# Convolution taps read from the projection's PSUM banks, and gate sums moved to another bank

## The chip, the cores and the metric

The kernel runs on all 8 cores of one Trainium2 chip, each with its own stream of instructions for five engines: TensorE (matmuls; PE in the profile, its weight loads PEld), VectorE (DVE), ScalarE (ACT), GpSimd (POOL) and SyncE (SP, which here only issues DMAs). The time is the device time of the slowest core in microseconds (us); smaller is better. Every core runs the same program: it works through the whole sequence up to its own 256 rows (shorter histories are padded with zeros) and writes its own 256 rows, so all cores have the same work.

## The reference, cut to what matters

One decoder layer: a mixer of gated DeltaNet heads beside short-convolution channels, then cross-attention into 256 memory rows, then a SwiGLU feed-forward. The change touches the first stage of the mixer, where keys, values and queries come from a projection, a causal convolution over four rows and a SiLU:

```
x: (1, 2048, 1024)   w_in: (1024, 3592)   conv_qkv_w: (4, 1536)
proj = rms_norm(x) @ w_in
qkv, z, a, b, sc_b, sc_c, sc_h = split(proj)
qkv = silu(causal_depthwise_conv(qkv, conv_qkv_w))      # 4 taps per channel
q, k, v = split(qkv); q, k = l2norm(q), l2norm(k)        # 4 heads of 128
g = -exp(a_log) * softplus(a + dt_bias);  beta = sigmoid(b)
gc = cumsum(g) within a chunk;  g_last = gc[-1]          # the "gate sums"
o = gated_delta_rule_chunked(q, k, v, g, beta)
```

All matrices are float32. The kernel computes its large products as three float32r matmuls each, from a high part and a low part of both operands.

## The kernel before, in words

The sequence is cut into 8 blocks of 256 rows (2 chunks of 128). The program is written as periods p = -3 to 7 of 17 slots each (`SLOTS`, `FIRST_PERIOD`), and each engine's stream is this double loop (from L1029 for PE, L1474 for ACT, L1668 for POOL, L1969 for DVE, L580 for SP). In period p the rows of block p+3 are normed and transposed, block p+2 is projected and convolved, block p+1 gets its decay matrices, block p has its triangular matrices inverted, and the chunks of block p-1 go through the recurrence (`chain`). Engines run in the order that is written down; they meet by semaphores alone.

Projection (`project`, L695): a block has 8 units of 128 channels (4 of keys, 4 of values), two slots each: unit u stands in slots 2u and 2u+1, half of its 24 matmuls in each. A unit's product has 260 columns (256 rows and a halo of 4 from the block before) and goes to PSUM bank u % 2, so two banks, 0 and 1, take turns. Counted through all blocks, unit i is number u of block b with i = 8b + u, and 64 to 67 are the units of the core's own queries, which are filled in at slots 0, 1, 3 and 4 of period 6 (`FILL`); units of the short convolution (`U_SC`) follow them in the same two banks.

Convolution: in slot 2u+1 ACT (`conv_copy`, L1249) reads the bank twice. The first pass (L1262) writes the first tap times the product into the destination tile (k_t, v_t or q_t) and adds 1 to `conv_first`; the second (L1264) copies all 260 columns to one of two SBUF tiles, `conv_in`, and adds 1 to `cin_ready`. Before these ACT waits until the convolution two units earlier is done (`conv_done`), as that used the same `conv_in`. In slot 2u+2 DVE (`convolve`, L1776) adds the other three taps from `conv_in`, each a multiply-add over 128x256 into the destination (L1786), the last of which adds 1 to `conv_done`. PE may write unit i into its bank when `cin_ready` says that unit i-2 has been copied (L706).

Around it, on DVE in the same period: the rows of the triangular inverses (`tri_rows_step`, slots 0 to 3, L1881 and L1885), the recurrence's `resid` (slot 1, L1798) and `state` (L1808), norm factors and rows (`norm_rows`, slots 3 and 9, L1716), low parts of the transposed rows (`norm_low`, L1722), and in the first periods the low parts of 8 weight units (`first_low`, L1689). PE's transposes of normed rows stand in slots 6, 9, 11 and 13 (`transposes`, L641). After the inverses SP sends them out and back by DMA (slots 4 and 5), and PE's first matmuls of the next levels (L811, slot 8) wait for this DMA. From period 5 on POOL makes low parts of weight units (`low`, L1633), in four pieces of 256 columns up to unit `U_XV`; that is so before and after.

Gate sums (`gate_step`, slot 15): PE makes two products of 8 columns into columns 264 to 280 of bank 0 (L690, L692), behind the product of unit 6; DVE copies them out (L1771, L1772). The bank `B_X` (6) holds in turn the gate columns of slot 0 (L672, L674), their transposes (L680) and the row transposes of half 0.

## Time and profile before

| what | us |
|---|---|
| three timed runs | 801.75, 807.11, 841.27 |
| their median | 807.11 |
| the profiled execution, device time | 807.33 |
| its span, slowest core (core 4) | 805.3 |
| spans of the 8 cores | 790.2 to 805.3 |
| busy on that execution's page: PE / DVE / ACT / POOL | 757.1 / 409.9 / 455.7 / 328.0 |

The profile shows one execution, core by core. Times in rows are microseconds from the start of the slowest core's span. About 2 us of the device time lie outside the span. The periods of the double loop can be told in the trace by their `L811` matmuls, 43.4 us apart in periods 1 to 4; period 5 begins near 309 us, period 6 near 358, and the loop has ended by about 485; the rest is output projection, attention and feed-forward. A core's clock row ("PEclk") is the share of full speed that TensorE was granted: 1.00 is 2.4 GHz and 0.50 is 1.2 GHz.

### The profile page before, as it was taken

What the parts mean: (1) busy time and instruction counts of PE and PEld (TensorE: products, weight loads), DVE (VectorE), ACT (ScalarE), POOL (GpSimd) and SP (SyncE); (2) the same over time, 40 slices, a digit from 0 to 9 for tenths busy, and PEclk for the clock granted to TensorE, in tenths of its full rate; (3) what the DMA queues carried; (4) which work ended last, traced back from release to release, by engine and by line L of the source; (5) the groups of instructions that cost most, each with busy time, mean ns of one, the idle gap of its engine ahead of it and who ended that gap; (6) DMA issues with size and microseconds to landing.
All of it is one profiled execution on the core that took longest, in us unless ns stands there. A gap on an engine that the chain in (4) does not pass through costs nothing.

```text
span 804.6 us, 17403 instructions; the slowest of 8 cores (790.2 to 805.3 us)
## 1 busy us (share of the span) xinstructions
PE 757.1 (94%) x6984; PEld 704.2 (88%) x6984; DVE 409.9 (51%) x1115; ACT 455.7 (57%) x981; POOL 328.0 (41%) x220
## 2 busy tenths in 40 slices
PE   6889989999999999898999999899979999999995
PEld 3889889999999998897898879889858999999994
DVE  4858786978788887969363522433332011010012
ACT  5657757677676767675573743454444344444443
POOL 1000000000000000436657665766346888888882
PEclk9999989999999999999999999999998999999999
DMA  7521232223223143565556454365163666656631
GB/s 211 151 85 55 59 77 48 64 61 61 64 38 87 22 91 76 137 186 111 153 140 176 134 169 117 105 186 150 58 190 124 184 183 187 183 186 188 187 119 53
DMA packets 70417, 97.63 MB, mean 121 GB/s; under 512 B 38017, under 2 KB 48577, under 8 KB 70338
## 3 DMA queue, kind: packets, MB, share of 16 engines
q1 hardware_dynamic: 70338, 96.53, 43.8%
q8 instruction: 55, 0.90, 0.5%
q14 instruction: 24, 0.20, 0.1%
HBM read 89.67 MB, written 6.85 MB: 120 GB/s over the span
## 4 chain that ended last, share of the span: by engine, by line
PE 72%; DVE 15%; ACT 5%; DMA 4%; issue 3%; SPq 1%; POOL 0%; DVEq 0%; ACTq 0%; POOLq 0%
PE PS L637 18%; PE PS L638 18%; PE PS L639 18%; DVE k_t L1786 3%; DVE tri_terms L1881 2%; PE PS L656 2%; DVE inv L1885 2%; DMA quad<-inv 2%; PE PS L817 2%; PE PS L790 2%; PE PS L740 1%; PE PS L725 1%; DVE x_in L1716 1%; PE PS L839 1%; PE PS L756 1%
## 5 line engine op out<-in xcount | busy, mean ns | idle before, releaser
L1642 POOL TENSOR_TENSOR w_lo<-w_raw,w_hi 128x1024 fp32r<-128x1024 f32 (+1 forms) x192 | 318.6, 1683 | 208.5 <-ACT w_hi L1201 208.5
L637 PE MATMUL PS<-xt_hi,w_hi 128*128 128x260 f32 (+1 forms) x704 | 212.2, 301 | 2.4 <-issue 1.5
L638 PE MATMUL PS<-xt_lo,w_hi 128*128 128x260 f32 (+1 forms) x704 | 202.0, 287 | 0.0
L639 PE MATMUL PS<-xt_hi,w_lo 128*128 128x260 f32 (+1 forms) x704 | 202.0, 287 | 0.0
L1201 ACT ACTIVATE w_hi<-w_raw 128x1024 fp32r<-128x1024 f32 x134 | 137.8, 1051 | 7.5 <-DMA w_raw<-in_w_units 7.3
L637 PEld LDWEIGHTS PS<-xt_hi,w_hi 128*128 128x128 f32 x704 | 136.4, 194 | 3.7 <-issue 2.9
L638 PEld LDWEIGHTS PS<-xt_lo,w_hi 128*128 128x128 f32 x704 | 136.3, 194 | 1.6 <-issue 1.6
L639 PEld LDWEIGHTS PS<-xt_hi,w_lo 128*128 128x128 f32 x704 | 136.1, 193 | 0.0
L637 PE MATMUL PS<-mt_hi,w_hi 128*128 128x256 f32 x416 | 118.8, 286 | 1.7 <-DVE mt_lo L1722 1.1
L638 PE MATMUL PS<-mt_lo,w_hi 128*128 128x256 f32 x416 | 118.4, 285 | 0.0
L639 PE MATMUL PS<-mt_hi,w_lo 128*128 128x256 f32 x416 | 118.3, 284 | 0.0
L1653 POOL CAST xt_hi<-xt_hi 128x32 fp32r<-128x32 f32 x7 | 1.5, 209 | 238.7 <-PE PS L639 238.3
L2125 DVE TENSOR_TENSOR ff_act<-ff_act,PS 128x256 f32<-128x256 f32 x22 | 9.3, 422 | 154.6 <-PE PS L639 154.6
L637 PEld LDWEIGHTS PS<-mt_hi,w_hi 128*128 128x128 f32 x416 | 80.4, 193 | 3.1 <-issue 2.3
L638 PEld LDWEIGHTS PS<-mt_lo,w_hi 128*128 128x128 f32 x416 | 80.4, 193 | 0.8
L639 PEld LDWEIGHTS PS<-mt_hi,w_lo 128*128 128x128 f32 x416 | 80.4, 193 | 0.0
L1786 DVE SCALAR_TENSOR_TENSOR v_t<-conv_in,cw,v_t 128x256 f32<-128x256 f32 x96 | 46.9, 489 | 16.7 <-ACT conv_in L1264 14.4
L1786 DVE SCALAR_TENSOR_TENSOR k_t<-conv_in,cw,k_t 128x256 f32<-128x256 f32 x96 | 47.3, 492 | 8.2 <-ACT conv_in L1264 5.9
L1606 ACT ACTIVATE ff_act<-PS 128x256 f32<-128x256 f32 x22 | 8.4, 384 | 59.8 <-PE PS L639 59.8
L656 PE MATMUL PS<-ctab,x_in 128*128 128x128 f32 x144 | 22.6, 283 | 15.8 <-DVE x_in L1716 8.8
L1262 ACT ACTIVATE v_t<-PS,cw 128x256 f32<-128x256 f32 x32 | 15.2, 476 | 37.0 <-PE PS L639 36.8
L1614 ACT ACTIVATE ff_hi<-ff_act 128x256 fp32r<-128x256 f32 x22 | 9.2, 417 | 45.3 <-DVE ff_act L2125 45.3
(254 smaller groups left out, 1435.7 us busy)
## 6 DMA issues: line engine op xcount, KB each, us to landing
w_raw<-in_w_units SPq DMA_DIRECT2D x134, 512.0 KB, 3.7
x_in<-in_x SPq DMA_DIRECT2D x16, 512.0 KB, 4.8
z_mat<-rows SPq DMA_DIRECT2D x8, 512.0 KB, 5.7
tri<-a_mat SPq DMA_DIRECT2D x16, 256.0 KB, 2.8
inv<-x_mat SPq DMA_DIRECT2D x2, 512.0 KB, 6.1
tri<-tri SPq DMA_DIRECT2D x32, 32.0 KB, 3.1
quad<-inv SPq DMA_DIRECT2D x32, 32.0 KB, 2.8
x_in<-in_mem SPq DMA_DIRECT2D x2, 512.0 KB, 6.6
```

The lines of the kernel that those rows point to most:

```text
L637: nc.tensor.matmul(dst, a_hi, b_hi, start=first, stop=False)
L638: nc.tensor.matmul(dst, a_hi, b_lo, start=False, stop=False)
L639: return nc.tensor.matmul(dst, a_lo, b_hi, start=False, stop=last)
L656: last = nc.tensor.transpose(turned(n, half)[:, i, :], src[:, k * P:(k + 1) * P], const("ident"))
L790: last = nc.tensor.matmul(heads(make_bank("gram", n % CPB))[:, hd, :], kc, kc, start=True, stop=True)
L817: last = nc.tensor.matmul(level_cols(c, hd)[first, cols], a[second, c, hd, first], right, start=True, stop=True)
L1201: act.activation(w_hi[s][:, :], w_raw[s][:, :], ACT.Copy).then_inc(S["w_hi"], 1)
L1262: act.activation(dst, PS[:, bank, first:first + BLK], ACT.Copy, scale=tap(0))\
L1642: last = pool.tensor_tensor(w_lo[s][:, cs], w_raw[s][:, cs], w_hi[s][:, cs].bitcast(f32), ALU.subtract)
L1786: dve.scalar_tensor_tensor(dst, src[:, at:at + BLK], tap(j), dst, ALU.mult, ALU.add)\
L1881: dve.scalar_tensor_tensor(terms, tri_rows[:, i:i + 1, 0:i + 1].broadcast_to([P, HALF_TRI, i + 1]), -1.0, inv_cols[:, :, 0:i + 1], ALU.mul ...
L1885: dve.tensor_reduce(inv_cols[:, :, i], terms, AX.X, ALU.add).then_inc(S["tri_step"], 1)
```

## The change

The copy to `conv_in` and the tiles themselves go. DVE's three taps read the product in its PSUM bank. PE waits with unit i until the convolution of unit i-2 is done (`conv_done`) instead of copied, here and at the query units and the first two units of the short convolution. ACT no longer waits for `conv_done` before the first tap. The gate sums go to columns 0 to 16 of bank `B_X`; for that they wait until DVE has made the low part of the row transposes' third half (slot 11), and the next block's gate columns wait for the copies of the sums (`gl`) in place of `sum`; the first unit of a block no longer waits for `gl`. The number of matmuls is the same.

```diff
-        conv_in = [sb(f"conv_in{i}", [P, COLS], at=conv_at + i * 1056) for i in range(2)]
...
-        GC_COLS, GL_COLS, ROW_COLS = 264, 272, 128
+        ROW_COLS = 128
...
# tensor, gate_step, slot 0
-                            pe.wait_ge(S["gate_dve"], (b - 1) * GATE_STEPS + GATE["sum"])
+                            pe.wait_ge(S["gate_dve"], (b - 1) * GATE_STEPS + GATE["gl"])
...
# tensor, gate_step, slot 15
-                        pe.wait_ge(S["cin_ready"], 2 * NH * b + 2 * NH - 1)
+                        pe.wait_ge(S["xt_lo"], half_no(CPB * (b + 1) + CPB - 1, 0))
                         w = CPB * NH
-                        nc.tensor.matmul(PS[:, 0, GC_COLS:GC_COLS + w], const("upto"), g_blk("g", b),
-                                         start=True, stop=True)
-                        nc.tensor.matmul(PS[:, 0, GL_COLS:GL_COLS + w], const("ones"), g_blk("g", b),
+                        nc.tensor.matmul(PS[:, B_X, 0:w], const("upto"), g_blk("g", b), start=True, stop=True)
+                        nc.tensor.matmul(PS[:, B_X, w:2 * w], const("ones"), g_blk("g", b),
                                          start=True, stop=True).then_inc(S["gc_full"], 1)
...
# tensor, project
                         elif u == 0:
                             pe.wait_ge(S["halo_ready"], 2 * (b + 1))
-                            pe.wait_ge(S["gate_dve"], (b - 1) * GATE_STEPS + GATE["gl"])
                         if i >= 2:
-                            pe.wait_ge(S["cin_ready"], i - 1)
+                            pe.wait_ge(S["conv_done"], i - 1)
...
# tensor, fill_unit
-                        pe.wait_ge(S["cin_ready"], 2 * NH * NBLK + v - U_Q - 1)
-                        if v == U_Q:
-                            pe.wait_ge(S["gate_dve"], LAST * GATE_STEPS + GATE["gl"])
+                        pe.wait_ge(S["conv_done"], 2 * NH * NBLK + v - U_Q - 1)
                         own_columns(v, v % 2)
...
-                            pe.wait_ge(S["cin_ready"], 2 * NH * NBLK + NH + v - U_SC - 1)
+                            pe.wait_ge(S["conv_done"], 2 * NH * NBLK + NH + v - U_SC - 1)
...
# scalar, conv_copy
                     act.wait_ge(S["prod"], i + 1)
-                    if i >= 2:
-                        act.wait_ge(S["conv_done"], i - 1)
...
                         .then_inc(S["conv_first"], 1)
-                    act.activation(conv_in[i % 2][:, :], PS[:, bank, 0:COLS], ACT.Copy)\
-                        .then_inc(S["cin_ready"], 1)
...
# vector, gate_step, slot 15
-                        dve.tensor_copy(g["gc"], PS[:, 0, GC_COLS:GC_COLS + w]).then_inc(S["gate_dve"], 1)
-                        dve.tensor_copy(g["t0"], PS[:, 0, GL_COLS:GL_COLS + w]).then_inc(S["gate_dve"], 1)
+                        dve.tensor_copy(g["gc"], PS[:, B_X, 0:w]).then_inc(S["gate_dve"], 1)
+                        dve.tensor_copy(g["t0"], PS[:, B_X, w:2 * w]).then_inc(S["gate_dve"], 1)
...
# vector, convolve
-                    dve.wait_ge(S["cin_ready"], i + 1)
                     dve.wait_ge(S["conv_first"], i + 1)
                     dst, tap = conv_tile(i)
-                    src = conv_in[i % 2]
+                    src = PS[:, i % 2, 0:COLS]
                     for j in (1, 2, 3):
```

## Rows read from the trace of the kernel before

**Rows 1.** Section 1 of the page: busy us (share) xinstructions of each engine

```profile
PE 757.1 (94%) x6984; PEld 704.2 (88%) x6984; DVE 409.9 (51%) x1115; ACT 455.7 (57%) x981; POOL 328.0 (41%) x220
```

**Rows 2.** Windows: one period, busy us and instructions of each engine, PEclk, DMA, GB/s

```profile
222.20:265.60 43.40, 43.27 (x547) 41.67 (x546) 36.11 (x115) 30.66 (x84) 0.36 (x2) 1.00 0.27 58
```

**Rows 3.** Groups by line and form: DVE, ACT (busy us, mean ns | idle before)

```profile
L1786 DVE SCALAR_TENSOR_TENSOR k_t<-conv_in,cw,k_t 128x256 f32<-128x256 f32 x96 | 47.2, 492 | 8.2 <-ACT conv_in L1264 5.9
...
L1798 DVE SCALAR_TENSOR_TENSOR resid<-PS,gate_w,v_beta 128x128 f32<-128x128 f32 x64 | 18.0, 344 | 24.4 <-PE PS L725 24.3
...
L1881 DVE SCALAR_TENSOR_TENSOR tri_terms<-tri,inv 128x128 f32<-128x128 f32 x8 | 2.4, 305 | 0.3
...
L1943 DVE SCALAR_TENSOR_TENSOR sc_acc<-sc_u,scw,PS 128x256 f32<-128x256 f32 x4 | 1.9, 481 | 0.1
...
L1264 ACT ACTIVATE conv_in<-PS 128x260 f32<-128x260 f32 x68 | 26.7, 392 | 0.0
```

**Rows 4.** Timeline of period 3 (start, us, what, idle before), and L811 one period earlier

```profile
231.10 1.52 DVE L1786 SCALAR_TENSOR_TENSOR k_t<-conv_in,cw,k_t 128x256 f32<-128x256 f32 x3
...
232.12 0.36 PE L637 MATMUL PS<-xt_hi,w_hi 128*128 128x260 f32 x1
...
236.27 0.23 PEld L811 LDWEIGHTS PS<-quad,a_mat 32*32 32x32 f32 x18 [0.34 <-DMA quad<-inv]
...
192.89 0.28 PE L811 MATMUL PS<-quad,a_mat 32*32 32x16 f32 x12 [0.95 <-DMA quad<-inv]
```

**Rows 5.** Timeline of period -2, the first block's units 3 to 5

```profile
33.03 1.52 DVE L1786 SCALAR_TENSOR_TENSOR k_t<-conv_in,cw,k_t 128x256 f32<-128x256 f32 x3
...
32.51 0.36 PE L637 MATMUL PS<-xt_hi,w_hi 128*128 128x260 f32 x1
...
36.31 1.06 ACT L1201 ACTIVATE w_hi<-w_raw 128x1024 fp32r<-128x1024 f32 x1
...
37.64 1.22 DVE L1689 TENSOR_TENSOR w_lo<-w_raw,w_hi 128x1024 fp32r<-128x1024 f32 x1
...
41.49 1.28 DVE L1716 SCALAR_TENSOR_TENSOR x_in<-x_in,stat_r,gain 128x1024 f32<-128x1024 f32 x1
...
42.83 0.38 PE L656 MATMUL PS<-ctab,x_in 128*128 128x128 f32 x1 [2.45 <-DVE x_in L1716]
```

**Rows 6.** Timeline of period 0, units 17 and 19

```profile
102.81 1.52 DVE L1786 SCALAR_TENSOR_TENSOR k_t<-conv_in,cw,k_t 128x256 f32<-128x256 f32 x3
...
103.04 0.63 PE L656 MATMUL PS<-ctab,x_in 128*128 128x128 f32 x4 [3.14 <-DVE gate_ab L1737]
...
103.42 0.37 PE L637 MATMUL PS<-xt_hi,w_hi 128*128 128x260 f32 x1
```

**Rows 7.** Timeline of period 5, units 57 and 59

```profile
321.58 2.40 DVE L1786 SCALAR_TENSOR_TENSOR k_t<-conv_in,cw,k_t 128x256 f32<-128x256 f32 x3
...
322.19 0.37 PE L637 MATMUL PS<-xt_hi,w_hi 128*128 128x260 f32 x1
...
338.59 0.66 PE L656 MATMUL PS<-ctab,x_in 128*128 128x128 f32 x4 [1.73 <-DVE x_in L1716]
```

**Rows 8.** Timeline of period 6: queries' units, POOL beside them

```profile
360.23 2.27 DVE L1786 SCALAR_TENSOR_TENSOR q_t<-conv_in,cw,q_t 128x256 f32<-128x256 f32 x3
...
360.62 5.95 POOL L1642 TENSOR_TENSOR w_lo<-w_raw,w_hi 128x256 fp32r<-128x256 f32 x8 [9.21 <-ACT w_hi L1201]
...
365.51 1.13 DVE L1798 SCALAR_TENSOR_TENSOR resid<-PS,gate_w,v_beta 128x128 f32<-128x128 f32 x4
...
371.08 0.28 PE L637 MATMUL PS<-xt_hi,w_hi 128*128 128x260 f32 x1
...
373.02 4.49 DVE L1786 SCALAR_TENSOR_TENSOR q_t<-conv_in,cw,q_t 128x256 f32<-128x256 f32 x6
...
382.00 0.30 PE L811 MATMUL PS<-quad,a_mat 32*32 32x16 f32 x8 [4.11 <-DMA quad<-inv]
```

**Rows 9.** Windows, PE alone, behind the idle time of 103.04 (PEclk, DMA, GB/s last)

```profile
104.40:107.80 3.40, 3.40 (x18) 0.50 0.39 75
```

More of the change, by code:

```diff
@@ L293, in block_kernel @@
                      "ab_full abt_ready abt_full gate_dve gate_act gc_full "
-                     "cin_ready conv_first halo_ready conv_step conv_done silu_done "
+                     "conv_first halo_ready conv_step conv_done silu_done "
                      "kt_full vt_full vb_ready ksq_ready kss_ready kln_ready krn_ready klb_ready "
```

## The prediction

> **What bounds the kernel now.** I read the page first. TensorE is busy 757.1 of 804.6 us, DVE and ACT about half [rows 1], so what ACT does less of is worth something only where TensorE waits for ACT. Then the same by period: in a steady period of 43.4 us TensorE is busy 43.27 us, DVE 36.11, ACT 30.66 [rows 2]. There the bound is TensorE's own queue; a new wait on it is paid unless an older wait behind it shrinks. Idle time of TensorE that could shrink lies in few places: 2.45 us in the first block, 3.14 in period 0, 1.73 in period 5, 4.11 in period 6 [rows 5 to 8], and before the matmuls that wait for the inverses' DMA 0.95 us in period 2 but at most 0.34 in the other steady ones [rows 4]. Last I set, for each of the 68 convolution units, the end of the third tap beside the start of the unit two later in the timeline, because that is the pair that the change ties together.
>
> **What goes: the copies.** 68 copies at 392 ns, 26.7 us of ACT [rows 3]. In steady periods they lie beside a TensorE that is full, so they bring nothing. Where DVE waits for the copy (its idle time before the taps [rows 3]) a convolution can begin 0.39 us earlier.
>
> **What is added: the bank is held through the taps.** Before, unit i needed its bank copied; now it needs three taps of about 0.5 us that stand in DVE's queue behind whatever DVE does in that slot. Behind the held unit in TensorE's queue stand the rest of the unit, the next transposes of rows, and the matmuls on the inverses; ACT and DVE wait for those. A wait on DVE ends 0.06 us after the end of the DVE row: the rows' scaling begins at 41.49 and takes 1.28, TensorE's transposes begin at 42.83 [rows 5]. I use that 0.06 throughout. In the trace of before, 18 of the 68 units begin ahead of the time at which their bank's taps end; the other 50 have reserve. Most of the 18 fall together, so each block has to be followed for itself.
>
> *First block (period -2).* The taps of unit 1 end at 33.03 + 1.52 = 34.55; unit 3 began at 32.51 [rows 5]. So unit 3 is 34.55 + 0.06 - 32.51 = 2.10 late, and with it ACT's read of its product, behind which ACT makes the high part of weight unit 7: 36.31 + 2.10 - 0.39 (no copy) = 38.02, done 1.06 later at 39.08. DVE's low part, at 37.64 before, is then 1.44 late, and all of DVE behind it, up to the scaled rows for which TensorE already waited 2.45 us [rows 5]. So the stalls of units 2 to 5 eat that idle time, but the rows arrive 1.44 later: **+1.44**. Bounds: 0 (if DVE keeps its order of arrival) and 2.10 (all of unit 3's stall).
>
> *Period -1.* Some taps are late by up to a steady period's amount or twice that, and ACT's queue ahead of the gate columns is 0.39 shorter: between -0.4 and +0.6; taken as 0.
>
> *Period 0.* DVE starts late here, behind the inverses' DMA. Unit 18's stall ends inside the 3.14 us for which TensorE waits anyway. The taps of unit 17 end at 102.81 + 1.52 = 104.33, unit 19 began at 103.42 [rows 6]: 0.91 + 0.06 = **+0.97**, with no idle time behind it.
>
> *Periods 1 to 4.* One unit a period is late. In period 3 the taps of unit 41 end at 231.10 + 1.52 = 232.62, and unit 43 began at 232.12: 0.50 + 0.06 = 0.56 [rows 4]; in the other three periods the same pair is late by as much within 0.02. DVE is busy without a break from the recurrence to these taps, so a later TensorE doesn't make them later, and the next units then have reserve. The wait recurs every period, since both sides count from the same matmul of the period. What absorbs it is the wait for the inverses' DMA: 0.95 in period 2 takes it all [rows 4]; in the others I count nothing (at most 0.34). So 3 x 0.56 = **+1.68**, between 1.0 and 4 x 0.56 = 2.24.
>
> *What a tap costs from PSUM.* The trace has no tap that reads PSUM. Nearest: a multiply-add with one input in PSUM, 128 columns wide, takes 344 ns (L1798), the widest one from SBUF alone 305 (L1881): 39 ns more. At 256 columns, L1943 with one PSUM input takes 481, a tap from SBUF 492: 11 less [rows 3]. I take 0, as the second pair has the tap's own shape, and keep 39 ns as the upper end: 0.12 a convolution, two convolutions on each of seven blocks' paths, 1.6 us.
> The Trainium skill ("VectorE: DVE Perf Modes", the section on the TRN2 errata) has VectorE's fixed cost at 58 cycles from SBUF and 120 from PSUM. Its 62 cycles are an estimated 65 ns a tap, 2.7 us by the same count, and the sum would be 812.6; the 481 against 492 does not bear it out for this shape.
>
> *Beside POOL (periods 5 and 6).* From 320 us on POOL makes low parts, and taps with both inputs in SBUF stretch: 2.40 for three at 321.58, 2.27 at 360.23 instead of 1.52 [rows 7, 8]. In the same stretch the four `resid` operations, one input in PSUM, keep their speed (1.13 us at 365.51 while POOL works from 360.62 to 366.57 [rows 8], 4 x 344 ns with the usual overlap). The new taps have that form, so I take 1.52 for them.
> Period 5: unit 58's stall ends in idle time, as in period 0. Unit 59 is late by 321.58 + 1.52 + 0.06 - 322.19 = 0.97. But DVE is 2.40 - 1.52 = 0.88 earlier at the scaled rows, for which TensorE waited 1.73 from 336.86 to 338.59 [rows 7]. Now TensorE comes at 336.86 + 0.97 = 337.83 and the rows at 337.71: **-0.76**. With POOL still in the way it would be 336.86 + 1.85 = 338.71, +0.12.
> Period 6: the taps at 360.23 lie between the inverse's rows, whose DMA ends TensorE's 4.11 us of waiting at 382.00; 2.27 - 1.52 = 0.75 less: **-0.75**. The first unit of the short convolution is held longest (it began at 371.08; its bank is free at 373.02 - 0.75 + 1.52 + 0.06 = 373.85), but from its start to the wait TensorE had 377.89 - 371.08 = 6.81 us of work, which now ends at 380.66, ahead of 381.25 [rows 8]: hidden. With POOL in the way: bank free at 373.02 + 2.25 + 0.06 = 375.33, work ends at 382.14, +0.14.
>
> *Gate sums.* The same two matmuls and copies. Their new wait is for a low part of slot 11, and the copies awaited by the next gate columns have half a unit of projection between; 0, and what it could cost is within the steps above.
>
> **Sum.** 1.44 + 0 + 0.97 + 1.68 - 0.76 - 0.75 = +2.6 us on the profiled execution's own 807.33 (its span of 805.3 and 2 us around it), which is 0.2 above the median of the runs: **809.9 us**, no change that a measurement of this kernel could tell (about 2%, 16 us).
>
> **Rivals.**
> 1. *The clock.* After the 3.14 us of idle time at 103 TensorE was granted half its speed (1.2 instead of 2.4 GHz) for 3.4 us [rows 9], so some 1.7 us of work were lost; the like follows the 2.45 us in the first block, the idle time in period 5 and that of period 6. The change cuts these pauses in two or three parts with matmuls between. If three of the falls don't happen: 809.9 - 5.1 = 804.8. For it: steady periods with pauses under 1 us keep full speed [rows 2, 4]. Against: the parts stay near each other.
> 2. *Taps dearer, POOL still in the way.* +1.6 and, by the alternatives above, +1.77: 813.3. For it, the 39 ns; against it, `resid` beside POOL [rows 3, 8].
> 3. *Every late bank is paid in full* (slower than before). Place: the transposes in slots 6, 9, 11 and 13, which stand behind the held unit; DVE's low parts of rows wait for them ahead of the next taps. If a held unit makes the next taps as late as itself, each of the 18 late units (from 0.1 to the 4.2 us of 371.08 against 373.02 + 4.49 / 2 = 375.27 [rows 8]) costs what it is late: together 25.1 + 18 x 0.06 = 26.2, 833.5 us. It decides where DVE waits for TensorE between two convolutions. Against: the late taps follow DVE's own work without a break, and idle time of 2.45, 3.14 and 4.11 us lies right behind most of them.
> 4. *It pays*: gains in periods 5 and 6 and the clock together with no start-up cost, 803; over 2% would need 16 us, more than the idle time that is left there.
>
> **Chances.** Forecast 0.56, clock 0.16, dearer taps 0.18, paid in full 0.06, pays 0.04. The unknown terms reach from 0 - 0.4 + 0.97 + 1.0 - 1.5 = about 0 to 2.1 + 0.6 + 0.97 + 2.24 + 0.26 + 1.6 = 7.8; with the falls of the clock below and the spread of equal runs (801.75 to 807.33) on both sides, 801 to 817. Faster by over 2% 0.03, within 0.91, slower 0.06.
>
> **What would show it.** Right: TensorE waits for the taps (L637 released by DVE's tap line) once in each of periods 1 to 4 by 0.5 to 0.7 us, for about 15 us over all blocks, while the waits for scaled rows and for the inverses' DMA shrink; taps of 480 to 490 ns also from 320 to 380 us; L811 still 43 to 44.5 us apart. Wrong: taps near 525 ns, several units held per steady period, L811 more than 45 us apart, or fewer stretches at half clock than before.

## The result, and the profile after

The changed kernel takes 819.47 us (median of 4 runs, 818.82 to 822.19) beside 806.25 (4 runs, 801.75 to 841.27) of the kernel before: 1.0207 times as long, 95% interval 1.0178 to 1.0235. Forecast were 809.9 us and a range of 801 to 817, so the result is slower than forecast and outside the range. (Some executions of any of these kernels are disturbed, with a mean clock down to 0.81 on the cores of a die; runs over 836 us are left out of the medians from here on.)

The first view to open with eight cores is the list of spans and mean granted clocks, here of the profiled execution (819.52 us):

```profile
core 0: 817.6 us, clock 0.946
core 1: 815.2 us, clock 0.948
core 2: 792.9 us, clock 0.988
core 3: 796.9 us, clock 0.984
core 4: 801.0 us, clock 0.985
core 5: 795.8 us, clock 0.985
core 6: 815.8 us, clock 0.948
core 7: 816.8 us, clock 0.948
```

Four cores are as fast as the kernel before (790.2 to 805.3), four are 20 us later at a lower clock. All four executions look like this: cores 0, 1, 6 and 7 in two of them, 2 to 5 in the other two. The windows of the feed-forward stage (us, busy us of TensorE, its weight loads, DVE, ACT, POOL with instructions, then PEclk, DMA share, GB/s) show it on one core of each kind:

```profile
core 0: us, PE busy (x) PEld busy (x) DVE busy (x) ACT busy (x) POOL busy (x), PEclk, DMA share, GB/s
620.00:770.00 150.00, 150.00 (x949) 141.92 (x948) 13.11 (x31) 56.18 (x78) 112.06 (x48) 0.81 0.53 165
...
core 2: us, PE busy (x) PEld busy (x) DVE busy (x) ACT busy (x) POOL busy (x), PEclk, DMA share, GB/s
620.00:770.00 150.00, 150.00 (x1067) 141.62 (x1066) 14.38 (x34) 63.83 (x88) 127.17 (x54) 1.00 0.59 181
```

Both cores are busy through all 150 us, with the same instructions, but core 0 gets through 949 matmuls and core 2 through 1067: 11% fewer, at a granted clock of 0.8125. By the trace's clock record that stretch runs from 611.4 and 611.2 us for 160.9 us on cores 0 and 1 and from 610.7 and 610.9 for 161.3 on 6 and 7; 161 x 0.11 = 18 us, which is about the distance of the four (means of 816.4 and 796.7 us). It is neither of the two levels, 1.2 and 2.4 GHz, of the prediction [rows 9], and the profiled execution of the kernel before has none of it. No line of the change runs in this stage.

Ahead of it the profile after answers to the rows of before. Section 1 of the page [rows 1], then groups by line and form [rows 3]:

```profile
PE 774.1 (95%) x6984; PEld 719.6 (88%) x6984; DVE 404.8 (50%) x1115; ACT 439.1 (54%) x913; POOL 324.5 (40%) x220
```

```profile
L636 PE MATMUL PS<-xt_hi,w_hi 128*128 128x260 f32 x640 | 192.3, 300 | 12.0 <-DVE k_t L1776 9.2 <-DVE q_t L1776 2.7
...
L1776 DVE SCALAR_TENSOR_TENSOR k_t<-PS,cw,k_t 128x256 f32<-128x256 f32 x96 | 46.2, 481 | 7.9 <-ACT k_t L1255 5.7
L1776 DVE SCALAR_TENSOR_TENSOR v_t<-PS,cw,v_t 128x256 f32<-128x256 f32 x96 | 45.8, 477 | 12.9 <-ACT v_t L1255 10.5
...
L1776 DVE SCALAR_TENSOR_TENSOR q_t<-PS,cw,q_t 128x256 f32<-128x256 f32 x12 | 5.7, 481 | 0.3
```

ACT has its 68 copies fewer (981 to 913 instructions, 16.6 us), taps from PSUM take 477 to 481 ns, also beside POOL (the q_t group), and TensorE waits 11.9 us for taps. Taps from SBUF took 492 [rows 3], but that mean has taps of period 5 in it that lie beside POOL; the part-wise version below, which has SBUF taps up to period 3 alone, shows 479 to 483. Nearly all of the waiting for taps replaces older waits, as TensorE's waits show (us in total, times, longest):

```profile
PE PS L636 <- DVE k_t L1776: 9.2, 11, 2.1
...
PE PS L655 <- DVE x_in L1707: 3.8, 4, 2.3
PE PS L636 <- DVE q_t L1776: 2.7, 1, 2.7
PE PS L808 <- DMA quad<-inv: 2.1, 2, 1.1
```

Scaled rows cost 8.1 us on the slowest core before and 3.8 here, gate rows 7.3 and 1.1, inverses' DMA 5.1 and 2.1. In the timeline the held units of periods 3 and 6 (start, us, idle before) answer to [rows 4, 8]:

```profile
232.75 1.51 DVE L1776 SCALAR_TENSOR_TENSOR k_t<-PS,cw,k_t 128x256 f32<-128x256 f32 x3
...
234.41 0.36 PE L636 MATMUL PS<-xt_hi,w_hi 128*128 128x260 f32 x1 [0.38 <-DVE k_t L1776]
...
368.45 2.94 DVE L1776 SCALAR_TENSOR_TENSOR q_t<-PS,cw,q_t 128x256 f32<-128x256 f32 x6
...
370.02 0.46 PE L636 MATMUL PS<-xt_hi,w_hi 128*128 128x260 f32 x1 [2.71 <-DVE q_t L1776]
```

One unit of the steady period waits 0.38 us for taps that end at 234.26. In period 6 six taps take 2.94 us instead of 4.49, and TensorE waits there for 2.71 us, ahead of the matmuls before which it waited 4.11 us for the inverse's DMA; that wait is gone on this core (0.33 us of it is left on core 4).

### The profile page after: what moved, and what is told of

Read it like the earlier page. It is cut to its first block, busy times and chain, and to the rows that moved or that the text cites. A ratio compares the mean times of both kernels' runs of the same rounds, so it can differ in the third digit from the quotient of the medians.

```text
span 817.6 us, 17204 instructions; the slowest of 8 cores (792.9 to 817.6 us)
## 1 busy us (share of the span) xinstructions
PE 774.1 (95%) x6984; PEld 719.6 (88%) x6984; DVE 404.8 (50%) x1115; ACT 439.1 (54%) x913; POOL 324.5 (40%) x220
## 4 chain that ended last, share of the span: by engine, by line
PE 75%; DVE 16%; ACT 4%; issue 2%; DMA 1%; POOL 0%; SPq 0%; DVEq 0%; ACTq 0%; POOLq 0%
PE PS L636 20%; PE PS L638 19%; PE PS L637 19%; DVE k_t L1776 3%; DVE tri_terms L1871 2%; DVE inv L1875 2%; PE PS L655 2%; DVE x_in L1707 2%; PE PS L787 2%; PE PS L814 2%; PE PS L722 1%; PE PS L753 1%; PE PS L836 1%; PE PS L737 1%; DVE resid L1788 1%
## 5 line engine op out<-in xcount | busy, mean ns | idle before, releaser
L636 PE MATMUL PS<-mt_hi,w_hi 128*128 128x256 f32 x416 | 124.6, 299 | 1.7 <-DVE mt_lo L1713 1.1
L638 PE MATMUL PS<-mt_hi,w_lo 128*128 128x256 f32 x416 | 124.0, 298 | 0.0
L636 PEld LDWEIGHTS PS<-mt_hi,w_hi 128*128 128x128 f32 x416 | 88.0, 212 | 3.2 <-issue 2.3
L637 PEld LDWEIGHTS PS<-mt_lo,w_hi 128*128 128x128 f32 x416 | 88.1, 212 | 0.9
L638 PEld LDWEIGHTS PS<-mt_hi,w_lo 128*128 128x128 f32 x416 | 87.9, 211 | 0.0
L1776 DVE SCALAR_TENSOR_TENSOR v_t<-PS,cw,v_t 128x256 f32<-128x256 f32 x96 | 45.8, 477 | 12.9 <-ACT v_t L1255 10.5
L1776 DVE SCALAR_TENSOR_TENSOR k_t<-PS,cw,k_t 128x256 f32<-128x256 f32 x96 | 46.2, 481 | 7.9 <-ACT k_t L1255 5.7
L636 PE MATMUL PS<-w_hi,ff_hi 128*128 128x512 f32 x88 | 37.4, 425 | 0.2 <-issue 0.2
L637 PE MATMUL PS<-w_lo,ff_hi 128*128 128x512 f32 x88 | 37.4, 425 | 0.0
L638 PE MATMUL PS<-w_hi,ff_lo 128*128 128x512 f32 x88 | 37.2, 423 | 0.0
```

The source lines that it names most:

```text
L636: nc.tensor.matmul(dst, a_hi, b_hi, start=first, stop=False)
L637: nc.tensor.matmul(dst, a_hi, b_lo, start=False, stop=False)
L638: return nc.tensor.matmul(dst, a_lo, b_hi, start=False, stop=last)
L1776: dve.scalar_tensor_tensor(dst, src[:, at:at + BLK], tap(j), dst, ALU.mult, ALU.add)\
```

## The experiments

Three theories stood at the start. A: the change brings the 0.8125 stretch on. B: the stretch belongs to the chip or the occasion. C: the held banks cost the 13 us. C is already hard to keep, with four cores at 793 to 801 us. The runs were made on five chips, called P to T here; times are compared on one chip only, each with runs of the kernel before beside it.

### Chip P: both kernels again, and the change's two parts

The kernel before, unchanged.

> The kernel before, unchanged, as control. Theory A (the 0.8125 stretch in the feed-forward stage is brought on by the change): its time stays at 802 to 808 us and no core has a stretch granted 0.8125 there. Theory B (the stretch belongs to the chip or the occasion, whatever the kernel): cores with such a stretch of some 160 us appear here too, in some execution, and with it times of 819 to 822 us. Theory C (held banks cost the time): as in A, and nothing said of clocks.

The changed kernel, unchanged.

> The changed kernel again. Theory A: about 819 us, with four cores at 0.8125 from about 611 us for some 161 us and the other four ending at 793 to 801 us. Theory B: either that, or with no such stretch some 797 to 803 us, as chance has it, independent of the kernel. Theory C: 819 us also on cores without a lowered clock, which the cores at 793 to 801 us already speak against.

Gate sums alone moved; copies and SBUF taps as before:

```diff
-pe.wait_ge(S["cin_ready"], 2 * NH * b + 2 * NH - 1)
+pe.wait_ge(S["xt_lo"], half_no(CPB * (b + 1) + CPB - 1, 0))
-nc.tensor.matmul(PS[:, 0, GC_COLS:GC_COLS + w], const("upto"), g_blk("g", b),
+nc.tensor.matmul(PS[:, B_X, 0:w], const("upto"), g_blk("g", b),
...
```

> The kernel before with the gate sums alone moved to the row transposes' bank; copies and taps as before. The step of the prediction: 0 +-1 us, so 802 to 808 us on a control of 806. Theory A with the gate sums as the part that brings the stretch on: 819 us with four cores at 0.8125. Theory A with the convolution as that part: no such stretch, 802 to 808 us.

The convolution alone; gate sums stay in bank 0, which then waits for the taps:

```diff
-pe.wait_ge(S["cin_ready"], i - 1)
+pe.wait_ge(S["conv_done"], i - 1)
...
-src = conv_in[i % 2]
+src = PS[:, i % 2, 0:COLS]
```

> The kernel before with the taps reading PSUM and the copies gone, the gate sums in their old bank. Theory A with the convolution as the part that brings the stretch on: about 819 us, four cores at 0.8125 from about 611 us, the other four at 793 to 803 us. If the gate sums are needed for it: 800 to 808 us without the stretch. Theory C: 819 us without it.

Medians: the kernel before 823.6 (12 runs; 14 others of it on this chip 826.6, ratio 0.9989, 0.9956 to 1.0022), changed 828.4 (8), gate sums alone 828.6 (8), convolution alone 828.3 (9). So the kernel before also loses its 805 us here. Its spans and clocks:

```profile
core 0: 814.9 us, clock 0.944
...
core 2: 808.0 us, clock 0.959
...
core 4: 819.6 us, clock 0.932
...
core 7: 819.0 us, clock 0.939
```

All eight cores show 0.8125 in the feed-forward stage: cores 0 to 3 in pieces of 15.1 us, cores 4 to 7 in one of 154 to 183 us (6 and 7 with a short one ahead). A piece begins within 0.3 us, each core counted from its own start, on both cores of a pair (0 and 1, 2 and 3, 4 and 5, 6 and 7). Cores 0 and 4 of the kernel before, in the window shown above for the changed one:

```profile
620.00:770.00 150.00, 150.00 (x990) 141.40 (x989) 13.98 (x33) 60.27 (x83) 117.24 (x50) 0.89 0.57 174
...
620.00:770.00 150.00, 150.00 (x947) 141.83 (x947) 13.16 (x32) 56.48 (x79) 111.50 (x48) 0.81 0.55 165
```

That refutes A in its plain form: the stretch needs no change. The gate sums alone, which hardly change a period (below), are as late as the full change here, and two sets of the kernel before are 3 us apart, so 5 us between kernels on this chip say little.

### Chip Q: the stretch comes and goes

The changed kernel again.

> The changed kernel once more, with the kernel before beside it. Theory A (the changed kernel brings the 0.8125 stretch on where the kernel before does not): where before stands at 802 to 808 us, this stands at 819 again, with four cores at 0.8125 for some 161 us. Theory B (the stretch belongs to the chip or the occasion): both show it or both don't, and the two stand within 5 us of each other. Under both, the stage ahead of the feed-forward one is unchanged: first group of period 0 to 4 later than before by 1 to 2.5 us in all, made up again by periods 5 and 6.

Copies and SBUF taps kept for the 48 units up to period 3, PSUM taps behind them:

```diff
+if i < COPIED:
+    act.activation(conv_in[i % 2][:, :], PS[:, bank, 0:COLS], ACT.Copy).then_inc(S["cin_ready"], 1)
...
+src = conv_in[i % 2] if i < COPIED else PS[:, i % 2, 0:COLS]
```

> The changed kernel, but with the ACT copies and the taps from SBUF for the units up to period 3 (48 units), PSUM taps from period 4 on. If the held banks cost 1.3 us ahead of period 0 and some 2.3 us in periods 0 to 3, and the gain of 0.9 to 2.7 us in periods 5 and 6 comes from the late units alone: steady periods of 43.3 to 43.4 us as before, periods 5 and 6 at 51.5 and 54.5 to 55.5 us as after, and 2 to 3 us less to period 7 than either kernel. If the early gain in ACT time is what makes periods 5 and 6 shorter: 52.5 and 56.8 us there, as before. The time follows only if the 0.8125 stretches are alike.

Feed-forward weights zero, instructions the same:

```diff
-act.activation(w_hi[s][:, :], w_raw[s][:, :], ACT.Copy).then_inc(S["w_hi"], 1)
+act.activation(w_hi[s][:, :], w_raw[s][:, :], ACT.Copy, scale=0.0 if v >= U_FF else 1.0)\
+    .then_inc(S["w_hi"], 1)
...
-last = pool.tensor_tensor(w_lo[s][:, cs], w_raw[s][:, cs], w_hi[s][:, cs].bitcast(f32),
+high_cols = w_hi[s][:, cs].bitcast(f32)
+last = pool.tensor_tensor(w_lo[s][:, cs], high_cols if v >= U_FF else w_raw[s][:, cs], high_cols,
                           ALU.subtract)
```

> The changed kernel with the feed-forward weights turned to zero while their halves are made (ACT scales the high half by 0, GpSimd subtracts the high half from itself): the same instructions, the feed-forward products left out of the output. If the 0.8125 stretch is set by what the multipliers draw: none in the feed-forward stage on any core, which then takes 192 to 194 us on each, and some 800 us in all. If it is set by the count of matmuls or by the occasion: as the changed kernel beside it.

A dead ACT copy behind each first tap:

```diff
+act.activation(conv_in[i % 2][:, 0:BLK].rearrange("p (c k) -> p c k", c=CPB),
+               const("ident").unsqueeze(1).broadcast_to([P, CPB, P]), ACT.Copy)\
+    .then_inc(S["cin_ready"], 1)
...
```

> The changed kernel with a dead ACT copy (ident twice, 256 columns, into the old buffer, read by nobody) behind each first tap, so that ACT has its 68 copies again while taps read PSUM. If the shorter periods 5 and 6 come from ACT's freed 27 us: they go back to 52.5 and 56.8 us. If they come from taps that GpSimd no longer slows: 51.5 and 54.5 to 55.5 us stay. Steady periods 43.8 us either way, up to 44.3 if ACT's first taps get late.

The kernel before stands at 804.4 us in the median of its 14 runs that show no stretch. The changed kernel gave 804.19 once, without a stretch, and 816.99, 820.09 and 821.08 with it. With zero products none of 8 executions shows it, on any core, at 804.1 us: 0.9985 times the kernel before (0.9956 to 1.0013). Core 2 of its profiled execution, in the window in which core 0 of the changed kernel above stood at 0.81:

```profile
620.00:770.00 150.00, 150.00 (x1065) 141.50 (x1064) 14.41 (x34) 64.37 (x89) 99.95 (x54) 1.00 0.62 187
```

1065 matmuls, as many as on a core without the stretch (1067 above), and full clock: what is multiplied decides, not how many matmuls there are. And 0.9985 is the price of the change without the stretch, in a program of the same instructions as the changed one: in the time of the slowest core none that can be told. That refutes C.

The part-wise version has 43.3 us again from period 2 to 3, but the time of the kernel before where no stretch shows (1.0007, 0.9986 to 1.0028), so it is no gain. It missed its expectation for period 5 (from its first group on the inverses to that of period 6, mean of the cores: 52.7 us, where 51.5 was expected and the result's kernel before takes 52.7); the next interval, 55.0, came as expected. Its group of period 7 comes at 430.1 us, 2 ahead of the changed kernel's, and these 2 us go ahead of the feed-forward stage: the scaling of the rows on DVE begins there 0.14 us behind a low part on POOL on all eight cores and takes 3.27 us. In the changed kernel it begins 0.05 us ahead of POOL, also on all eight, and takes 1.28.

The dead copies, 28.4 us of ACT (one run, 821.14 us), don't bring the old length of the late periods back: on the six cores whose clock is not lowered there the group of period 7 comes 54.3 us after that of period 6 on every one, as in the changed kernel, where the kernel before took 55.1 to 57.5. The tap groups of that kernel beside the copies:

```profile
L1784 DVE SCALAR_TENSOR_TENSOR q_t<-PS,cw,q_t 128x256 f32<-128x256 f32 x12 | 5.7, 482 | 1.7 <-ACT q_t L1256 1.4
...
L1262 ACT ACTIVATE conv_in<-ctab 128x256 f32<-128x256 f32 x68 | 28.4, 418 | 0.0
```

So ACT's freed time is not what shortens them.

On this chip the stretch can be counted by pairs. Theory S now: a pair trips, that is, shows the stretch, where its two cores go through the stage in step. Pairs of the result's four executions and of this chip's (before 15, changed 4, part-wise 9, dead copies 1), by the difference of their two spans (executions with a core's mean clock under 0.94 are left out, six on this chip):

| spans apart by | pairs | with the stretch |
|---|---|---|
| up to 1.1 us | 22 | 13 |
| 1.2 to 2.8 us | 18 | 6 |
| over 2.8 us | 92 | 0 |

(One of the 13, with the dead copies, had its stretch ahead of the feed-forward stage.) The 0 holds for the executions counted: the six left out have eight pairs over 2.8 us apart with both mean clocks under 0.94. The spans are taken at the end, but five profiles (both kernels' of the result, and of this chip changed, part-wise and dead copies) show the same at the entry: the five pairs with a stretch in the stage reach its first matmul 0.1 to 2.6 us apart; of 14 pairs without one, three reach it 0.1 to 0.9 us apart and eleven 3.1 or more.

The kernel before has 9 of its 60 pairs within 2.8 us, and one execution of 15 with a stretch. The changed kernel (result and this chip) has 19 of 32 within 2.8 us, and 7 executions of 8. In step but with zero products: 0 of 16 pairs.

### Chip R: what sets it off, and the hold alone

The changed kernel again.

> The changed kernel once more, for the count of the pairs of cores (0 and 1, 2 and 3, 4 and 5, 6 and 7) that show the stretch at 0.8125. Theory S (a pair trips when its two cores go into the feed-forward stage in step, and the change makes pairs go in step more often): pairs whose spans differ by over 3 us show none, about half of those within 1.1 us do; the kernel before, beside it, has spans of a pair 4 to 5 us apart in the median and shows a stretch in about 1 execution of 16, this one in most. Theory B (the occasion alone): stretches spread alike over both kernels and over all differences. On a chip where every pair trips under both kernels nothing is told apart.

Zero feed-forward weights on odd cores, through the inputs (`U_FF` is the first feed-forward unit):

```diff
+blank[U_FF:] = 0.0
...
+if core % 2:
+    in_maps[-1]["in_w_units"] = blank
```

> The changed kernel with feed-forward weights of zero on the odd cores alone (core-wise inputs; the feed-forward products of odd cores are left out of the output). If a pair of cores trips by what its two cores draw together: no stretch at 0.8125 in the feed-forward stage on any core, all at 192 to 194 us there, 802 to 806 us in all. If a core trips by itself or the whole chip by its sum: stretches stay on some even cores, and times of 815 to 822 us where they do.

The kernel before, TensorE waiting for the last tap:

```diff
-pe.wait_ge(S["cin_ready"], i - 1)
+pe.wait_ge(S["conv_done"], i - 1)
...
```

> The kernel before, copies and SBUF taps kept, but TensorE waits for the last tap instead of the copy: the held bank alone, one copy (0.39 us) longer than in the changed kernel. If one unit of a steady period is held, as the prediction has it: periods of 44.1 to 44.4 us (43.3 before, 43.8 with the change). If the change's price had another source than the held bank: 43.3 to 43.8. Periods 5 and 6 at 52.5 us and 57 us or more, as GpSimd and ACT are as before.

The kernel before with fillers ahead of the feed-forward stage:

```diff
+for i in range(FILLERS):      # 10
+    nc.tensor.matmul(PS[:, 7, 0:256], state[:, 0, :], flat(state[:, :, :])[:, 0:256], start=True, stop=True)
 for half in range(2):
     transposes(N_FFN + 1, half)
```

> The kernel before with 10 matmuls of the (dead) state into a free bank, in TensorE's idle 5 us ahead of the feed-forward stage, so that the granted clock doesn't fall to 0.50 there (6.8 to 10.2 us at half speed on every core now). If that fall costs half its length: 3.4 to 5 us less on each core, 799 to 801 us where the kernel before stands at 804. If the fillers delay the last two transposes or the clock falls all the same: 803 to 806 us. If going in faster trips more pairs to 0.8125: 815 us and more in some executions.

Cores 0 to 3 of this chip trip in all 10 executions of the changed kernel (826.1 us) and in those of the kernel before (824.8), whatever the distance of a pair's cores; so S holds on some chips alone, and this one tells nothing apart by it. With zero weights on odd cores there is no stretch in the feed-forward stage on any core, even ones included, in the profile, and 807.9 us (3 runs). Core 0, 1057 matmuls at full clock, against 949 at 0.81 in the result's changed kernel:

```profile
620.00:770.00 150.00, 150.00 (x1057) 141.21 (x1057) 15.26 (x36) 64.72 (x89) 126.46 (x54) 1.00 0.62 186
```

Ahead of that stage, where all eight cores multiply by full weights, the same profile has 30 to 48 us at 0.8125 on every core. POOL's busy time there (126.46 us) is that of full weights, so its shorter time with zero products (99.95) isn't what keeps the clock up. And no core trips in the stage by its own products alone. A pair with a zero partner or two dense cores of a die instead of four: this run fits both.

The hold alone takes 833.3 us (3 runs), 8.5 more than the kernel before beside it. It missed its expectation, in a way that helps. Steady periods are 43.8 us, as with the whole change, not 44.1 to 44.4. By that number alone the price could have another source than the held bank; the timeline shows the held unit itself. The copy ahead of the taps doesn't add, since DVE comes to these taps from other work. The held unit (timeline, core 4), and the taps of the queries beside POOL (groups):

```profile
232.32 1.52 DVE L1786 SCALAR_TENSOR_TENSOR k_t<-conv_in,cw,k_t 128x256 f32<-128x256 f32 x3
...
233.99 0.36 PE L637 MATMUL PS<-xt_hi,w_hi 128*128 128x260 f32 x1 [0.42 <-DVE k_t L1786]
```

```profile
L1786 DVE SCALAR_TENSOR_TENSOR q_t<-conv_in,cw,q_t 128x256 f32<-128x256 f32 x12 | 8.3, 696 | 0.3
```

With SBUF taps a query's tap takes 696 ns here, from PSUM 481. From the first group on the inverses in period 5 to that of period 6 the hold alone takes 55.6 us (mean of 8 cores), 3.3 more than the kernel before (52.3 on chip P), the changed kernel on this chip 51.4. Taps that POOL doesn't slow are thus worth 4.2 us there (ACT's copies, which the hold alone still has, are not it: with the dead copies the interval is 51.6), and they are why the hold is paid back.

The fillers lower the median by 2.9 us on this chip (822.0 from 824.8, with ranges that overlap), 4.9 on the next. In the timeline of core 7 they fill the pause, and short waits remain:

```profile
595.62 4.29 PE L1161 MATMUL PS<-state 128*128 128x256 f32 x19
600.85 1.28 PE L656 MATMUL PS<-ctab,xs 128*128 128x128 f32 x8 [0.94 <-DVE xs L1719]
603.11 0.39 PE L637 MATMUL PS<-mt_hi,w_hi 128*128 128x256 f32 x1 [0.98 <-POOL w_lo L1645]
```

The fall to 0.50 is gone on seven of the eight cores, but on all eight a piece at 0.8125 begins shortly ahead of the fillers or within them. The medians are of slowest cores, all with the long stretch; on cores 4 to 7, which don't have it, the mean span falls by 1.3 us here (802.3 to 801.0), on cores 0 to 3 by 2.6. That is less than the 3.4 to 5 us expected from half of the fall's length: in the result's profile of the kernel before, 3.3 to 4.6 of its 6.8 to 10.2 us lie ahead of the stage's first matmul, where TensorE has little to do.

### Chip S: entry or steady draw

The changed kernel again; odd cores with zero weights for the first 9 of the stage's 66 units (the edit is shown against the run with odd cores above); the fillers on the kernel before and on the changed one.

```diff
-    blank[U_FF:] = 0.0
+    blank[U_FF:U_FF + 9] = 0.0
```

> The changed kernel beside the kernel before, for counts. Theory S (pairs in step trip, and the change puts them in step): on a chip where the kernel before stands at 802 to 808 us, this one is bimodal, at 804 or 816 to 822 us, with the stretch in most executions and only in pairs whose spans are within 3 us; on a chip where every pair of a die trips under the kernel before too, the two differ by 0 to 3 us. Theory B (the occasion alone): the same share of executions with a stretch under both kernels.

> The changed kernel with zero weights on the odd cores for the first 9 of the feed-forward stage's 66 units (27 us; these products are left out of the output there), full weights afterwards. If a pair trips by its common entry: no stretch in the feed-forward stage, 802 to 808 us. If it trips by the steady draw of both: the stretch starts some 30 us later than in the changed kernel (about 640 us), on the same share of executions, and times are 3 us below those of tripped ones at most.

> The kernel before with 10 filler matmuls ahead of the feed-forward stage, on another chip: 3.4 to 5 us less than the kernel before, as on the last one (822.0 against 825.9 us), where the same share of pairs trips; 815 us and more in some executions if the fillers put pairs in step.

> The changed kernel with the same fillers. The fall to 0.50 ahead of the feed-forward stage is gone on every core: 3.4 to 5 us less than the changed kernel in executions of the same kind (800 us without the 0.8125 stretch, 814 to 818 us with it). Theory S: the stretch as often as in the changed kernel, since the pairs come to the stage as they did.

Under the two kernels cores 0 to 3 trip here in every execution and 4 to 7 in none. The kernel before 831.6 us (11 runs), changed 833.4 (7), fillers 826.7 (8) and, on the changed kernel, 829.7 (9). On cores 4 to 7 the mean span is 796.1 us under the kernel before and 798.5 under the changed one; the fillers take off 1.0 and 0.3 us there, and 3.0 and 2.5 on cores 0 to 3. In their profiles 3.4 us of the fall are left on two cores under either kernel. Late odd cores: 828.7 (5), 4.7 below the changed kernel where 3 at most were expected, and the stretch begins at 643.9 to 644.7 us on all four, at 617.9 to 620.6 in the changed kernel. Core 0's windows, ahead of that and behind:

```profile
616.00:643.00 27.00, 27.00 (x195) 25.58 (x195) 3.39 (x8) 11.79 (x18) 21.87 (x10) 1.00 0.59 188
660.00:800.00 140.00, 140.00 (x881) 132.30 (x881) 11.96 (x29) 53.69 (x74) 104.09 (x44) 0.81 0.52 161
```

Core 0 has had its own full weights from the start; its clock falls once core 1's are no longer zero. So it is the products of several cores at a time, not their entry into the stage.

### Chip T: pair or die

Zero weights on cores 2, 3, 6 and 7 (both pairs' halves dense or zero together); zero weights on 1 and 5 alone (edits against the run with odd cores).

```diff
-if core % 2:
+if core % 4 >= 2:      # first run
+if core in (1, 5):     # second run
```

> The changed kernel with feed-forward weights of zero on cores 2, 3, 6 and 7 (their feed-forward products are left out of the output), full weights on both cores of the pairs 0-1 and 4-5. If a pair is what sets the stretch off: 0.8125 in the feed-forward stage on 0-1 or 4-5 where the changed kernel shows it there on this chip, none on the other four. If three dense cores of a die are needed: none on any core, 802 to 808 us.

> The changed kernel with feed-forward weights of zero on cores 1 and 5 alone (left out of the output likewise): three dense cores on each die, one of them with a zero partner. If a pair is what sets it off: the stretch on 2-3 or 6-7 only, none on cores 0 and 4. If three dense cores of a die do: all four cores of a die that trips, with core 0 or core 4 among them.

Inconclusive: 0.9992 times the kernel before (0.9971 to 1.0013) and 1.0001 (0.9976 to 1.0026), with no stretch at 0.8125 in either profile. One run of the second took 833.1 us, with mean clocks of 0.89 on cores 4 and 5 and 0.93 on 6 and 7; no trace of it was kept. The kernel before shows no run at 815 to 836 us here, and the changed kernel itself wasn't run on this chip, so one can't say whether the zeros or the chip kept the stretch away. What they add is two more prices of the change without a stretch: in the slowest core none that can be told, in the mean of the cores 2.2 and 2.5 us (798.6 and 798.8, 796.3 before).

## Why the prediction was wrong

The step that failed is one that the prediction did not take: its sum ended with period 6, and it let everything behind, the feed-forward stage above all, keep the clock of the one execution that it had. Its first rival, the clock, looked at falls to 0.50 behind pauses alone [rows 9], and at none that many cores bring about together. From its first transposes to its last matmul that stage takes 191.5 to 193.0 us on every core at full clock, a quarter of the span, and 209.4 to 209.7 on the four late cores: some 17 us more, which outweighs every term of the sum.

By its own steps, on the mean of the eight cores, over 4 profiles that have the old kernel up to the feed-forward stage and 9 that have the new one (start of the first group on the inverses in a period, L811 before):

| stretch | before | after | change | forecast |
|---|---|---|---|---|
| start to period 0 | 105.21 | 107.34 | +2.13 | +2.41 (1.44 + 0 + 0.97) |
| period 0 to 4 | 170.95 | 173.35 | +2.40 | +1.68 |
| period 4 to 7 | 153.78 | 151.47 | -2.31 | -1.51 |
| sum | 429.94 | 432.16 | +2.22 | +2.58 |

The means mix chips; one profile of each kind on one chip gives sums of -0.1 (the result's two), +1.8 (P), +3.3 (R) and +2.8 (S, both with fillers on the old kernel).

- **First block, period 0**: near the forecast in sum, which is 0.3 too high.
- **Steady periods**: one held unit each, for 0.38 us (0.56 forecast), and 43.8 us instead of 43.35. The step missed that the wait for the DMA in period 2 stays behind the held unit (1.04 us in the result's profile, one of the two in the list of waits above; 0.95 before [rows 4]), so all four periods pay, not three: +2.40. The held unit starts 0.15 us after its taps end, where 0.06 was used.
- **Tap from PSUM at the price of one from SBUF**: right, 477 to 481 ns against 479 to 483 (the 492 that the prediction compared with has taps beside POOL in it). The Trainium skill ("VectorE: DVE Perf Modes", TRN2 errata) has a fixed cost of 120 cycles from PSUM against 58 from SBUF, for an estimated 65 ns more a tap; the rows differ from it, 2 ns less, and they decide.
- **Beside POOL**: the mechanism is shown (481 against 696 ns for the same query taps with and without PSUM, 51.4 against 55.6 us). The gain was sized 0.8 us too low. Fewer microseconds at half clock, 26.0 a core instead of 30.8 in the two first profiles, are in it: rival 1 in part.
- **Gate sums**: near 0, as forecast: 105.85, 170.99 and 154.55 in the one profile of their run alone, against 105.76, 170.84 and 153.82 of the kernel before beside it.
- **Paid in full** (rival 3): refuted; the waits for taps replace older ones, and the sum to period 7 is +2.2, not 26.
- **From cores to the metric**: the time is that of the slowest core. On chip Q the cores without a stretch are 1.4 us later on average (798.4 with zero products, 797.0 before), but 7.0 instead of 10.8 us apart, so the slowest is as late as before (2.2 to 2.5 us later and 7.3 to 7.6 instead of 11.9 apart on chip T). The sum was made on one core and taken for all.

What brought the 0.8125 on is shown as far as this: non-zero products on more than one core (zero products on all cores or on odd ones alone: none), products in the stage and not the entry into it, and a chip that lets it happen: on P, R and S both kernels trip alike, and the changed one is then 1.3 to 4.8 us later by medians. That the change makes it frequent on chip Q, and in the result's runs, by putting pairs in step is an association (19 trips among 40 counted pairs within 2.8 us, none among 92 farther apart; 9 of 60 pairs were within 2.8 us under the kernel before, 19 of 32 under the changed one), not shown as the cause: all cores run one program, and no run set a pair's distance. Which chip the result's runs used isn't known. Pair or die stays open.

The Trainium skill ("TensorE: Matmul & The Clock Gate", Seeing it yourself) has a limiter that takes a whole die to 13/16 of the clock once three of its cores run dense matmuls, that zero operands don't trip. The trace agrees on the 0.8125 and on zeros; it differs on the die, where two of four cores fall and the other two keep 1.00 (the spans at the top), and on that it holds while the load lasts (last section). By that rule every execution would have lost some 17 us or more under both kernels, and 804 us stands on chips Q and T. The runs decide.

## What to carry to other kernels

A sum of instruction times holds for a granted clock. Ask for every long dense stage, also those that the change doesn't touch, at which clock other executions and other chips run it, and put its price beside the sum as a rival; compare kernels only where the list of spans and clocks agrees. Look at the mean of the cores beside the slowest: here an edit that cost a core 1.4 to 2.5 us left the slowest where it was, because it narrowed the spread, and with it more pairs ran in step. Fillers in a pause ahead of a dense stage lowered the medians by 2.9 to 4.9 us, the one edit tried that beat both versions on the two chips on which it ran, but a core without the long stretch gained 0.3 to 1.3 us by them.

## What the runs showed of the hardware

- The granted clock has a third value here, 0.8125, that begins on both cores of a pair within 0.3 us. How long it holds differs by chip, and on chips P and R by die: 159.6 to 162.9 us in the result's run and on chip Q, even where it began at 381.5 us, far ahead of the feed-forward stage (cores 2 and 3 with the dead copies, which then went through that stage without it); 15.1 us pieces on cores 0 to 3 of chip P, 15.2 on cores 4 to 7 of chip R, and up to 183 us on the other die of both; up to 193 us on chip S.
- At 0.8125 of the clock the stage makes 0.89 of its matmuls, not 0.81. From one matmul's start to the next it takes 0.133 us instead of 0.120 at 256 columns and 0.263 instead of 0.229 at 512 (means, core 0 and core 2 of the changed kernel, 620 to 770 us), so a part of that time doesn't follow the clock. The groups of both cores in that window:

```profile
L638 PE MATMUL PS<-mt_hi,w_lo 128*128 128x256 f32 x255 | 77.6, 304 | 0.0
...
L638 PE MATMUL PS<-mt_hi,w_lo 128*128 128x256 f32 x287 | 81.2, 283 | 0.0
```

- Taps with both inputs in SBUF take 479 to 483 ns ahead of POOL's work and 673 to 697 in the mean of the queries' taps beside it; from PSUM 476 to 482 in either place.
- A scaling of 128x1024 on DVE with both inputs in SBUF takes 1.28 us where it begins 0.05 us ahead of POOL's subtraction (changed kernel, ahead of the feed-forward stage) and 3.27 us where it begins 0.14 us behind it (part-wise version), on all eight cores of both profiles.
